# Another order of calls on four engines in a hybrid attention and feed-forward block

## The chip, the cores and the metric

The kernel runs on 8 cores of one Trainium2 chip, as one program on all of them; no core talks to another. The metric is the device time of the slowest core, in microseconds (us): 264.08 us as the median of two runs (263.51 to 264.66). The trace below is of one more execution, which took 263.52 us, and shows its slowest core, core 3.

## The reference

One layer of a streaming encoder on 1024 tokens of width 1024, all in float32:

```
h   = RMSNorm(x);  z = h @ W_in  -> [A: q | k | v][B: c_q | c_kv | k_rope][gate_A | gate_B]
y_A = attention in a window of 128 tokens, 8 query heads, 2 key heads of 64, ALiBi, sinks, QK-norm
y_B = latent attention: q = norm(c_q) @ w_uq, k and v = norm(c_kv) @ w_ukv, 8 heads,
      rotary part shared by the heads, QK-norm, chunk-causal over all earlier tokens
m   = sigmoid(gate_A) * (y_A @ W_branch_A) + sigmoid(gate_B) * (y_B @ W_branch_B)
x   = x + m @ W_out
x   = x + relu(RMSNorm(x) @ W_ff1)^2 @ W_ff2
```

## The kernel before

**Tiling.** Each core owns 128 queries (one token tile) and computes everything for these alone. The keys and values of branch B are needed for all 8 token tiles, so every core computes the latent c_kv of all 1024 tokens, its own tile first (tile 0), its halo of branch A in tile 1.

**Units.** All large weights come as 106 units of 128x1024 float32 (512 KB): 0 to 7 for q, k, v, c_q; 8 and 9 (w_uq) for the queries of B; 10 to 25 for the two gates (`gate_unit(0)` to `(15)`); 26 to 29 branch A; 30 to 33 branch B; 34 to 41 W_out; 42 to 73 W_ff1; 74 to 105 W_ff2. A unit is a chain over four engines: SyncE loads it (`unit_load`, L494); ScalarE rounds it, times a gain, to a high part in one of 4 buffers (`split_hi`, L692); VectorE subtracts for the low part, in place of the raw weights (`split_lo`, L1405 and L1407); TensorE makes the products high x high, high x low and low x high (`unit`, L1042), six matmuls of 128x512 in all for most units. The high part of unit u waits until TensorE has used unit u - 4, and a load waits until its slot's last unit was used (9 slots early, 18 late).

**The latent tiles of B.** For token tile n: SyncE loads the tile of x transposed (`x_load`) and in its natural form (`x_nat_load`, waits for the square of tile n - 2 on ScalarE); TensorE makes c_kv and k_rope in full float32 (`z_tile`, L1071); ScalarE reads them and sums squares (`z_read`, `z_squares`); TensorE transposes c_kv (`ckv_transpose`); ScalarE and VectorE split it (`ckvT_high`, `ckvT_low`); TensorE makes keys and values (`kv_tile`, L1094); ScalarE copies and squares the keys (`k_square`); VectorE reads the values (`v_read`, L1519) and sums the squares (`key_sum`); GpSimd makes the scales by powers (`token_scales`, `key_scales`, L572); VectorE scales and rotates the keys (`key_scale`, `key_rope`, L1548); TensorE transposes them (`key_transpose`, L1051); ScalarE reads them into `kT` (`kT_read`). `z_tile(n)` waits for `ckvT_low(n - 2)`, as its PSUM bank holds that transpose.

**Stages in time.** Start and tiles 0 to 2 to 18.5 us; units 0 to 7 to 33 us; then to about 105 us the middle stage, in which the other latent tiles, the gate units and branch A's attention alternate on TensorE; the attention of branch B to 142 us (per head: `probs_b_transpose`, `scores_b` of a later head, `values_b`, with the softmax of a head on VectorE, `row_max`, and ScalarE, `exp_b`); the branches' products and the merge to 155 us (`merged_transpose`, `mT_high`, `mT_low`, `out_unit`); W_out and the feed-forward to 258.5 us; then the last store.

**What sets the order.** No scheduler: each engine runs the calls in the order in which its block makes them, and meets the others at semaphores. So a call that waits holds up all that is behind it on its engine, and SyncE's loads wait in line too. All SyncE loads go through one queue. The order before comes from loops over the tile n and the head h, with exceptions by number.

**Functions of ScalarE.** Sines early, then the exponentials of both softmaxes (`exp_table` fetches their table ahead), at the end of the attention the sigmoid of the gates (`gate_sigmoid`, L879). A table load is put ahead of an activation whose function is not in the table that is loaded; copies and squares need none.

## Time and profile before

| what | value |
|---|---|
| median of the runs | 264.08 us (2 runs) |
| profiled execution, its time | 263.52 us |
| span of its slowest core (3) | 261.7 us; the cores 260.2 to 261.7 us |
| TensorE busy | 250.2 us (96%), 1300 matmuls |
| VectorE, ScalarE, GpSimd busy | 213.4 us (82%), 200.1 us (76%), 72.5 us (28%) |
| bytes from HBM | 66.76 MB, 257 GB/s over the span |
| chain that ended last | TensorE 75%, VectorE 9%, GpSimd 6%, issue 4%, DMA 3%, ScalarE 2% |

The span is the time from the first to the last instruction on a core; what lies around it, 1.8 us here, belongs to the execution's time too. TensorE's busy time counts each matmul to its modelled end: matmuls overlap, so consecutive starts of a 128x512 matmul lie closer together than its duration, and an idle time that the profile shows is shorter than what the next start was late by.

### The profile page before, as it was taken

The page shows a single profiled execution, that of the slowest core. Times are in us where ns is not written, and L with a number is a line of the kernel's source. Part 1 is how long each engine was busy: PE and PEld are TensorE (multiplying, and loading weights), DVE is VectorE, ACT ScalarE, POOL GpSimd, SP SyncE. Part 2 cuts the span into 40 slices and gives each one's busy share as a digit, 9 for nine tenths or more (in the row PEclk, how much of TensorE's full clock was granted, in tenths as well). Part 3 has the DMA queues.
Part 4 walks back from the last instruction along what each step waited for, and adds up shares of the span by engine and source line. Part 5 has one row for each costly group of instructions (what it writes and reads, how often), then busy time and mean ns, then how long its engine had stood idle before and what let it go on. Part 6 is the DMA issues. An engine that isn't in the chain of part 4 may idle for free.

```text
span 261.7 us, 3760 instructions; the slowest of 8 cores (260.2 to 261.7 us)
## 1 busy us (share of the span) xinstructions
PE 250.2 (96%) x1300; PEld 206.8 (79%) x1300; DVE 213.4 (82%) x286; ACT 200.1 (76%) x291; POOL 72.5 (28%) x116
## 2 busy tenths in 40 slices
PE   6799999998999999999999989999999999999995
PEld 6698876777889888499998768787888888888883
DVE  1339887978998699987867998996989898988882
ACT  3159777998889886967765667889999989777760
POOL 1883948898898452000000000000000000000000
PEclk9999999999999999999999999999999999999999
DMA  6999999999859874697035899999999999999002
GB/s 175 290 337 327 317 309 322 320 298 343 285 162 291 281 252 142 168 297 259 0 98 152 239 290 300 307 344 332 344 340 332 307 319 340 336 339 332 16 1 80
DMA packets 19491, 67.53 MB, mean 258 GB/s; under 512 B 2440, under 2 KB 2954, under 8 KB 19342
## 3 DMA queue, kind: packets, MB, share of 16 engines
q1 hardware_dynamic: 19024, 67.18, 80.1%
q8 instruction: 10, 0.16, 0.2%
q10 hardware_dynamic: 448, 0.12, 0.2%
q14 instruction: 9, 0.07, 0.1%
HBM read 66.76 MB, written 0.52 MB: 257 GB/s over the span
## 4 chain that ended last, share of the span: by engine, by line
PE 75%; DVE 9%; POOL 6%; issue 4%; DMA 3%; ACT 2%; SPq 0%; DVEq 0%; POOLq 0%; ACTq 0%
PE PS L1042 49%; PE PS L1051 7%; PE PS L1242 5%; PE PS L1071 5%; PE PS L1226 4%; DMA xT<-in_x_all 3%; POOL k_scale L572 2%; DVE w_lo L1405 2%; PE PS L1094 2%; DVE w_lo L1407 2%; ACT w_hi L692 1%; POOL c_to_x L641 1%; PE PS L1175 1%; POOL qk_scale L572 1%; PE PS L1173 1%
## 5 line engine op out<-in xcount | busy, mean ns | idle before, releaser
L1407 DVE SCALAR_TENSOR_TENSOR w_lo<-raw,w_first,w_hi 128x1024 fp32r<-128x1024 f32 (+1 forms) x57 | 70.7, 1276 | 7.3 <-ACT w_hi L692 7.3
L692 ACT ACTIVATE w_hi<-raw,w_first 128x1024 fp32r<-128x1024 f32 (+2 forms) x58 | 63.9, 1131 | 5.4 <-PE PS L1042 2.7
L1405 DVE TENSOR_TENSOR w_lo<-raw,w_hi 128x1024 fp32r<-128x1024 f32 x48 | 57.7, 1222 | 5.9 <-ACT w_hi L692 5.9
L692 ACT ACTIVATE w_hi<-raw 128x1024 fp32r<-128x1024 f32 x48 | 50.0, 1057 | 11.4 <-PE PS L1042 11.1
L1071 PE MATMUL PS<-w_first,xT 128*128 128x160 f32 x128 | 22.8, 342 | 2.8 <-DMA xT<-in_x_all 2.8
L1071 PEld LDWEIGHTS PS<-w_first,xT 128*128 128x128 f32 x128 | 21.5, 224 | 3.5 <-issue 3.5
L1042 PE MATMUL PS<-w_hi,x2T_hi 128*128 128x512 f32 x64 | 20.6, 403 | 0.0
L1042 PE MATMUL PS<-w_lo,x2T_hi 128*128 128x512 f32 x64 | 20.2, 397 | 0.1
L1042 PE MATMUL PS<-w_hi,uT_hi 128*128 128x512 f32 x64 | 20.3, 397 | 0.0
L1042 PE MATMUL PS<-w_lo,uT_hi 128*128 128x512 f32 x64 | 20.1, 396 | 0.0
L1042 PE MATMUL PS<-w_hi,x2T_lo 128*128 128x512 f32 x64 | 20.1, 395 | 0.0
L1042 PE MATMUL PS<-w_hi,uT_lo 128*128 128x512 f32 x64 | 20.0, 394 | 0.0
L1042 PE MATMUL PS<-w_hi,hT_hi 128*128 128x512 f32 (+1 forms) x56 | 17.6, 407 | 0.0
L1042 PE MATMUL PS<-w_lo,hT_hi 128*128 128x512 f32 (+1 forms) x56 | 16.5, 384 | 0.6 <-DVE w_lo L1407 0.6
L1242 PEld LDWEIGHTS PS<-v_nat,pT 128*128 128x128 f32 x128 | 15.5, 192 | 1.3 <-ACT pT L871 0.7
L1042 PE MATMUL PS<-w_hi,hT_lo 128*128 128x512 f32 (+1 forms) x56 | 16.0, 378 | 0.0
L1242 PE MATMUL PS<-v_nat,pT 128*128 128x64 f32 x128 | 15.3, 272 | 0.0
L1042 PEld LDWEIGHTS PS<-w_lo,x2T_hi 128*128 128x128 f32 x64 | 11.9, 188 | 3.4 <-DVE w_lo L1407 0.6
L1042 PEld LDWEIGHTS PS<-w_lo,uT_hi 128*128 128x128 f32 x64 | 12.0, 188 | 3.0
L572 POOL TENSOR_TENSOR k_scale<-k_ms,minus_half 128x8 f32<-128x8 f32 x8 | 14.2, 1771 | 0.7
L1042 PEld LDWEIGHTS PS<-w_hi,uT_lo 128*128 128x128 f32 x64 | 12.0, 188 | 2.9
L1042 PEld LDWEIGHTS PS<-w_hi,x2T_lo 128*128 128x128 f32 x64 | 12.0, 188 | 2.9
(244 smaller groups left out, 497.8 us busy)
## 6 DMA issues: line engine op xcount, KB each, us to landing
raw<-in_w SPq DMA_DIRECT2D x64, 512.0 KB, 7.7
raw<-in_wg SPq DMA_DIRECT2D x16, 512.0 KB, 11.7
raw<-in_wq SPq DMA_DIRECT2D x8, 512.0 KB, 13.2
x_nat<-in_x_tokens SPq DMA_DIRECT2D x8, 512.0 KB, 10.5
raw<-in_wo SPq DMA_DIRECT2D x8, 512.0 KB, 9.1
xT<-in_x_all SPq DMA_DIRECT2D x7, 512.0 KB, 13.2
raw<-in_wa SPq DMA_DIRECT2D x4, 512.0 KB, 10.6
raw<-in_wb SPq DMA_DIRECT2D x4, 512.0 KB, 4.6
```

What stands on the lines that cost most here:

```text
L572: return pool.tensor_tensor(out, in_, minus_half[0:in_.shape[0], 0:in_.shape[1]], ALU.pow)
L641: pool.tensor_scalar(c_to_x[:, c], c_ms, cx_scale[:, n, 0:1], cx_scale[:, n, 1:2], ALU.mult, ALU.mult).then_inc(c_to_x_ready, 1)
L692: act.activation(w_hi[u % HI_RING][:, start:w], raw[s][:, start:w], ACT.Copy, scale=1.0 if g is None else g).then_inc(hi_done, 1)
L1042: ins = pe.matmul(out, sides[low_side], w[:, c], start=first and n == 0, stop=last and n == 2)
L1051: ins = pe.transpose(out_of(i), tile, ident[0:k, 0:k])
L1071: ins = pe.matmul(PS[:, z_bank(n), 0:CR], xT[n % 3][:, k, :], w_ckv[k], start=k == 0, stop=k == KD - 1)
L1094: ins = pe.matmul(out, a, w[:, c], start=i == 0, stop=i == 2)
L1173: pe.matmul(out, pt_own[:, g, :], kva_own[:, 1, n, :], start=g == 0, stop=False, skip_group_check=True)
L1226: ins = pe.matmul(out, q, k[:, c], start=i == 0, stop=i == len(products) - 1)
L1242: ins = pe.matmul(PS[:, 6, h * V_DIM:(h + 1) * V_DIM], pT[h % 2][:, k, :], v_nat[:, k, h * V_DIM:(h + 1) * V_DIM], start=k == 0, stop=k == ...
L1405: dve.tensor_tensor(w_lo[s][:, 0:w], raw[s][:, 0:w], hi, ALU.subtract).then_inc(unit_ready, 1)
L1407: dve.scalar_tensor_tensor(out=w_lo[s][:, 0:w], in0=raw[s][:, 0:w], scalar=g, in1=hi, op0=ALU.mult, op1=ALU.subtract).then_inc(unit_ready, 1)
```

## The change

It writes the order of calls on SyncE, ScalarE, TensorE and VectorE out, call by call, in another order. GpSimd's loop is written out too, in the order that it had. No call is added or dropped, no shape, buffer or size changes. One wait moves: `branch_unit(26)`, the first of branch A, now waits for the split of y_A by itself, as it now comes ahead of the first `probs_b_transpose`, which held that wait for it.

- TensorE: `z_tile(3)`, `z_tile(4)` and `z_tile(5)` come earlier (ahead of `kv_tile(1)`, ahead of `key_transpose(0)`, and after two gate units), the gate units later: units 2 to 6 of them then stand close together, with `kv_tile(3)` and `key_transpose(2)` between them. In the attention of B, `branch_unit(26)` stands behind `scores_b(1)` and `branch_unit(27)` behind `scores_b(7)`, where both stood with heads 6 and 7; scores and values come in pairs of heads.
- SyncE: `x_load(3)` ahead of unit 9, `x_load(4)` ahead of unit 10, `x_load(5)` ahead of unit 13; the masks and the gates' bias behind unit 18.
- ScalarE: in the same sense; `gate_sigmoid` comes ahead of `exp_b(7)`, where it came behind it; `split_hi(29)` and `split_hi(30)` ahead of `exp_b(5)`.
- VectorE: in the same sense; `mT_low(0)` comes ahead of `split_lo(35)`, where it came behind it.
- In the feed-forward, the second and third `u_transpose` (and their reads) move three units back: from behind `ff1_unit(20)` and `ff1_unit(28)` to behind `ff1_unit(23)` and `ff1_unit(31)`; `x2_transpose(1)` moves one unit forward.

The diff, cut to its core: the lines that stay and those that are added (the loops that they replace are those of the kernel above).

```diff
@@ block.sync @@
             x_nat_load(0)
             unit_load(8)
+            x_load(3)
+            key_positions_load()
             unit_load(9)
             x_nat_load(1)
+            x_load(4)
             unit_load(10)
             unit_load(11)
+            unit_load(12)
+            x_nat_load(2)
+            x_load(5)
+            unit_load(13)
+            unit_load(14)
+            unit_load(15)
+            x_nat_load(3)
+            unit_load(16)
+            unit_load(17)
+            x_nat_load(4)
+            x_load(6)
+            unit_load(18)
+            bias_load()
             mask_loads()
+            unit_load(19)
+            x_nat_load(5)
+            unit_load(20)
+            x_load(7)
+            unit_load(21)
+            unit_load(22)
+            unit_load(23)
+            x_nat_load(6)
+            x_nat_load(7)
...
@@ block.scalar @@
             z_read(2)
             split_hi(2)
             split_hi(3)
             split_hi(4)
             split_hi(5)
+            split_hi(6)
+            z_squares(2)
+            ckvT_high(1)
             sines()
             split_hi(7)
             wkv_high()
             x_square(0)
             cq_read()
             kva_read()
             cqT_high()
+            split_hi(8)
+            k_square(0)
             split_hi(9)
+            x_square(1)
+            k_square(1)
+            ckvT_high(2)
+            z_read(3)
+            z_squares(3)
             split_hi(10)
             qb_read()
             split_hi(11)
+            ckvT_high(3)
+            z_squares(4)
+            split_hi(12)
+            kT_read(0)
+            x_square(2)
+            halo_scales()
+            k_square(2)
+            query_squares()
+            split_hi(13)
+            split_hi(14)
+            kT_read(1)
+            split_hi(15)
+            k_square(3)
+            x_square(3)
+            z_read(4)
+            split_hi(16)
+            z_squares(5)
+            split_hi(17)
+            kT_read(2)
+            ckvT_high(4)
+            z_read(5)
+            qaT_read()
+            x_square(4)
+            kaT_read()
+            split_hi(18)
+            k_square(4)
+            ckvT_high(5)
+            kT_read(3)
+            window_values()
+            exp_table()
+            qT_read()
+            split_hi(19)
+            x_square(5)
+            z_read(6)
+            z_squares(6)
+            split_hi(20)
+            exp_a(0)
+            kT_read(4)
+            k_square(5)
+            ckvT_high(6)
+            split_hi(21)
+            pt_own_read(0)
+            split_hi(22)
+            split_hi(23)
+            x_square(6)
+            z_read(7)
+            z_squares(7)
+            k_square(6)
+            ckvT_high(7)
+            kT_read(5)
+            split_hi(24)
+            x_square(7)
+            split_hi(25)
+            q_high()
+            exp_a(1)
+            k_square(7)
+            kT_read(6)
+            split_hi(26)
+            pt_own_read(1)
+            split_hi(27)
+            split_hi(28)
+            kT_read(7)
             yAT_high()
             exp_b(0)
+            k_high(3)
+            exp_b(1)
+            pT_read(0)
+            k_high(4)
+            exp_b(2)
+            pT_read(1)
+            k_high(5)
+            exp_b(3)
+            pT_read(2)
+            k_high(6)
+            exp_b(4)
+            pT_read(3)
+            split_hi(29)
+            k_high(7)
             split_hi(30)
+            exp_b(5)
+            pT_read(4)
+            exp_b(6)
+            pT_read(5)
+            gate_sigmoid()
+            exp_b(7)
+            pT_read(6)
+            pT_read(7)
             split_hi(31)
             yBT_high()
+            split_hi(32)
+            split_hi(33)
+            split_hi(34)
+            split_hi(35)
             mT_high(0)
...
@@ branch_unit @@
 
-                if u == U_B:
+                if u == U_A:
+                    pe.wait_ge(yAT_ready, 1)
+                elif u == U_B:
...
@@ block.tensor @@
+            qkc_unit(0)
+            ckv_transpose(1)
+            qkc_unit(1)
+            qkc_unit(2)
+            qkc_unit(3)
+            qkc_unit(4)
+            qkc_unit(5)
+            qkc_unit(6)
+            qkc_unit(7)
+            ckv_transpose(2)
             cq_transpose()
             kv_tile(0)
+            z_tile(3)
+            kv_tile(1)
             uq_unit(0)
             uq_unit(1)
+            z_tile(4)
+            ckv_transpose(3)
+            key_transpose(0)
+            kv_tile(2)
+            gate_unit(0)
+            gate_unit(1)
+            z_tile(5)
+            key_transpose(1)
+            gate_unit(2)
+            kv_tile(3)
+            gate_unit(3)
+            gate_unit(4)
+            gate_unit(5)
+            key_transpose(2)
+            gate_unit(6)
+            ckv_transpose(4)
+            qa_transpose()
+            ckv_transpose(5)
+            gate_unit(7)
+            ka_transpose()
+            kv_tile(4)
+            key_transpose(3)
+            z_tile(6)
+            qb_transpose()
+            gate_unit(8)
+            scores_a(0)
+            kv_tile(5)
+            gate_unit(9)
+            ckv_transpose(6)
+            key_transpose(4)
+            z_tile(7)
+            probs_a_transpose(0)
+            gate_unit(10)
+            kv_tile(6)
+            values_a(0)
+            gate_unit(11)
+            ckv_transpose(7)
+            key_transpose(5)
+            gate_unit(12)
+            scores_a(1)
+            first_scores()
+            kv_tile(7)
+            gate_unit(13)
+            key_transpose(6)
+            gate_unit(14)
+            probs_a_transpose(1)
+            gate_unit(15)
+            values_a(1)
+            key_transpose(7)
+            yA_transpose()
             scores_b(0)
             scores_b(1)
+            branch_unit(26)
+            probs_b_transpose(0)
+            scores_b(2)
+            values_b(0)
+            probs_b_transpose(1)
+            scores_b(3)
+            scores_b(4)
+            probs_b_transpose(2)
+            values_b(1)
+            values_b(2)
+            probs_b_transpose(3)
+            scores_b(5)
+            scores_b(6)
+            probs_b_transpose(4)
+            values_b(3)
+            values_b(4)
+            probs_b_transpose(5)
+            scores_b(7)
+            branch_unit(27)
+            probs_b_transpose(6)
+            values_b(5)
+            probs_b_transpose(7)
+            values_b(6)
+            values_b(7)
+            branch_unit(28)
             yB_transpose()
+            branch_unit(29)
+            branch_unit(30)
+            branch_unit(31)
+            branch_unit(32)
             merged_transpose(0)
+            branch_unit(33)
             out_unit(0)
             out_unit(1)
...
+            ff1_unit(0)
+            x2_transpose(1)
+            ff1_unit(1)
...
+            ff1_unit(23)
+            u_transpose(1)
+            ff1_unit(24)
...
+            ff1_unit(31)
+            u_transpose(2)
...
@@ block.vector @@
             split_lo(6)
+            ckvT_low(1)
             split_lo(7)
             wkv_low()
+            q_read()
+            cqT_low()
+            window_squares()
+            split_lo(8)
+            v_read(0)
+            key_sum(0)
             key_distance()
             split_lo(9)
             rotate_key(0)
+            ckvT_low(2)
+            key_scale(0)
+            key_rope(0)
+            key_sum(1)
+            score_gains()
+            v_read(1)
             split_lo(10)
             split_lo(11)
+            split_lo(12)
+            own_sums()
+            ckvT_low(3)
+            rotate_key(1)
+            key_scale(1)
+            key_rope(1)
+            key_sum(2)
+            v_read(2)
+            split_lo(13)
+            split_lo(14)
+            rotate_key(2)
+            split_lo(15)
+            query_sums()
+            key_scale(2)
+            key_rope(2)
+            key_sum(3)
+            split_lo(16)
+            scale_own()
+            split_lo(17)
+            ckvT_low(4)
+            v_read(3)
+            rotate_key(3)
+            rotate_query()
+            key_scale(3)
+            key_rope(3)
+            split_lo(18)
+            key_sum(4)
+            ckvT_low(5)
+            gate_bias(0)
+            v_read(4)
+            rotate_key(4)
+            key_scale(4)
+            key_rope(4)
+            split_lo(19)
+            scores_a_bias(0)
+            split_lo(20)
+            v_read(5)
+            key_sum(5)
+            ckvT_low(6)
+            rotate_key(5)
+            split_lo(21)
+            pt_halo_read(0)
+            key_scale(5)
+            key_rope(5)
+            yA_read(0)
+            split_lo(22)
+            key_sum(6)
+            ckvT_low(7)
+            v_read(6)
+            rotate_key(6)
+            split_lo(23)
+            scores_a_bias(1)
+            key_scale(6)
+            key_rope(6)
+            split_lo(24)
+            first_row_max()
+            key_sum(7)
+            split_lo(25)
+            rotate_key(7)
+            pt_halo_read(1)
+            v_read(7)
+            key_scale(7)
+            key_rope(7)
+            split_lo(26)
+            yA_read(1)
+            gate_bias(1)
             row_max(0)
             yAT_low()
             row_max(1)
             q_low()
+            pT_read(0)
+            k_low(3)
+            row_max(2)
+            k_low(4)
+            pT_read(1)
+            row_max(3)
+            split_lo(27)
+            pT_read(2)
+            k_low(5)
+            row_max(4)
+            k_low(6)
+            pT_read(3)
+            row_max(5)
+            k_low(7)
+            pT_read(4)
+            row_max(6)
+            pT_read(5)
+            row_max(7)
+            split_lo(28)
+            pT_read(6)
+            split_lo(29)
+            pT_read(7)
             split_lo(30)
             yB_read()
             gate_a(0)
             split_lo(31)
             yBT_low()
+            gate_a(1)
             split_lo(32)
             split_lo(33)
             gate_b(0)
             split_lo(34)
+            mT_low(0)
             split_lo(35)
             gate_b(1)
             split_lo(36)
             split_lo(37)
+            mT_low(1)
...
```

## Rows read from the trace of the kernel before

**Rows 1.** The profile's page: busy time and share of each engine.
```profile
PE 250.2 (96%) x1300; PEld 206.8 (79%) x1300; DVE 213.4 (82%) x286; ACT 200.1 (76%) x291; POOL 72.5 (28%) x116
```

**Rows 2.** Windows: stretch, its us; busy us of PE, PEld, DVE, ACT, POOL; clock; DMA.
```profile
33.00:70.00 37.00, 34.57 (x191) 27.89 (x190) 30.98 (x66) 31.57 (x63) 29.95 (x43) 1.00 1.00 320
70.00:105.00 35.00, 34.75 (x212) 29.73 (x211) 31.58 (x65) 29.36 (x61) 21.89 (x34) 1.00 0.68 220
105.00:142.00 37.00, 36.35 (x249) 31.33 (x249) 29.18 (x39) 27.26 (x37) 0.00 (x0) 1.00 0.55 167
142.00:155.00 13.00, 12.07 (x55) 8.96 (x54) 12.57 (x15) 8.23 (x9) 0.00 (x0) 1.00 0.84 244
155.00:258.50 103.50, 103.30 (x464) 82.90 (x462) 90.91 (x83) 85.46 (x86) 0.00 (x0) 1.00 0.85 278
```

**Rows 3.** Waits of PE: waiting instruction <- releaser: us, times, longest.
```profile
PE PS L1042 <- DVE mT_lo L1661: 0.8, 1, 0.8
PE PS L1051 <- DVE k_nat L1548: 0.7, 1, 0.7
PE PS L1051 <- ACT probs L864: 0.6, 1, 0.6
PE PS L1042 <- DVE w_lo L1407: 0.6, 1, 0.6
PE PS L1051 <- ACT cq_nat L771: 0.5, 1, 0.5
PE PS L1051 <- DVE kva_halo L1490: 0.4, 1, 0.4
PE PS L1051 <- DVE a_nmax L1573: 0.2, 1, 0.2
```

**Rows 4.** Timeline of PE, gate unit 1 and a latent tile: start, us, instructions, idle before.
```profile
40.66 0.62 PE L1042 MATMUL PS<-w_hi,hT_lo 128*128 128x512 f32 x2
41.12 0.73 PE L1042 MATMUL PS<-w_hi,hT_hi 128*128 128x512 f32 x2
42.44 0.73 PE L1042 MATMUL PS<-w_lo,hT_hi 128*128 128x512 f32 x2 [0.59 <-DVE w_lo L1407]
...
44.35 2.34 PE L1071 MATMUL PS<-w_first,xT 128*128 128x160 f32 x16
```

**Rows 5.** DVE by form: xcount | busy us, mean ns | idle before.
```profile
L1407 DVE SCALAR_TENSOR_TENSOR w_lo<-raw,w_first,w_hi 128x1024 fp32r<-128x1024 f32 x55 | 68.7, 1286 | 7.1 <-ACT w_hi L692 7.1
L1479 DVE TENSOR_REDUCE qk_ss<-sq_own 128x10 f32<-128x640 f32 x1 | 0.8, 801 | 0.0
```

**Rows 6.** Timeline of ACT at the end of B's attention.
```profile
132.92 1.21 ACT L864 ACTIVATE probs<-PS,b_bias,qb_scale 128x1024 f32<-128x1024 f32 x1 [2.22 <-DVE b_bias L1604]
134.72 1.28 ACT L879 ACT_TABLE_LOAD   x1
136.01 1.91 ACT L879 ACTIVATE gate<-gate 128x2048 f32<-128x2048 f32 x1
```

**Rows 7.** ACT by form, as rows 5: the read of transposed probabilities.
```profile
L871 ACT ACTIVATE pT<-PS 128x512 f32<-128x512 f32 x8 | 4.7, 588 | 0.2 <-PE PS L1051 0.2
```

**Rows 8.** Timeline of PE in that attention: one head.
```profile
112.95 1.05 PE L1051 MATMUL PS<-small,probs 128*128 128x128 f32 x8
115.23 1.89 PE L1242 MATMUL PS<-v_nat,pT 128*128 128x64 f32 x16
116.96 1.04 PE L1051 MATMUL PS<-small,probs 128*128 128x128 f32 x8
```

**Rows 9.** Timeline of ACT: high parts of units 10 and 11, after their loads.
```profile
37.56 1.15 ACT L692 ACTIVATE w_hi<-raw,w_first 128x1024 fp32r<-128x1024 f32 x1 [0.41 <-DMA raw<-in_wg]
39.91 1.15 ACT L692 ACTIVATE w_hi<-raw,w_first 128x1024 fp32r<-128x1024 f32 x1 [0.50 <-DMA raw<-in_wg]
```

**Rows 10.** Timeline of DVE in the merge.
```profile
148.92 2.35 DVE L1405 TENSOR_TENSOR w_lo<-raw,w_hi 128x1024 fp32r<-128x1024 f32 x2
151.19 0.68 DVE L1661 TENSOR_TENSOR mT_lo<-PS,mT_hi 128x512 fp32r<-128x512 f32 x1
```

More of the change, by code:

```diff
@@ L539, in _ @@
             x_load(2)
-            for u in range(U_QKC, U_UQ):
-                unit_load(u)
-                if u == 3:
-                    key_positions_load()
+            unit_load(0)
+            unit_load(1)
+            unit_load(2)
+            unit_load(3)
+            unit_load(4)
+            unit_load(5)
+            unit_load(6)
+            unit_load(7)
             wkv_load()
@@ L566, in _ @@
+            store(0)
+            store(1)
+            store(2)
             sp.wait_ge(out_written, 16 * len(OUT_PARTS))
@@ L1013, in _ @@
+            split_hi(40)
+            split_hi(41)
+            split_hi(42)
+            split_hi(43)
             x2T_high(0)
-            split_hi(U_FF1 + 2)
-            split_hi(U_FF1 + 3)
-            split_hi(U_FF1 + 4)
+            split_hi(44)
+            split_hi(45)
+            split_hi(46)
             x2T_high(1)
-            for u in range(U_FF1 + 5, N_UNITS):
-                split_hi(u)
-                if u in (U_FF1 + 9, U_FF1 + 10):
-                    x2_square(u - U_FF1 - 9)
-                n = u - 3 - U_FF1
-                if n % KD == 0 and 1 <= n // KD <= 4:
-                    relu(n // KD - 1)
-                    relu_square(n // KD - 1)
-                if n % KD == 5 and 1 <= n // KD <= 4:
-                    uT_high(n // KD - 1)
+            split_hi(47)
@@ new lines, in _ @@
+            split_hi(48)
+            split_hi(49)
+            split_hi(50)
+            split_hi(51)
+            x2_square(0)
+            split_hi(52)
+            x2_square(1)
+            split_hi(53)
+            relu(0)
+            relu_square(0)
+            split_hi(54)
+            split_hi(55)
+            split_hi(56)
+            split_hi(57)
+            split_hi(58)
+            uT_high(0)
+            split_hi(59)
+            split_hi(60)
+            split_hi(61)
+            relu(1)
@@ new lines, in _ @@
+            relu_square(1)
+            split_hi(62)
+            split_hi(63)
+            split_hi(64)
+            split_hi(65)
+            split_hi(66)
+            split_hi(67)
+            split_hi(68)
+            split_hi(69)
+            uT_high(1)
+            relu(2)
+            relu_square(2)
+            split_hi(70)
+            split_hi(71)
+            split_hi(72)
+            split_hi(73)
+            split_hi(74)
+            split_hi(75)
+            split_hi(76)
+            split_hi(77)
@@ new lines, in _ @@
+            uT_high(2)
+            relu(3)
+            relu_square(3)
+            split_hi(78)
+            split_hi(79)
+            split_hi(80)
+            split_hi(81)
+            split_hi(82)
+            uT_high(3)
+            split_hi(83)
+            split_hi(84)
+            split_hi(85)
+            split_hi(86)
+            split_hi(87)
+            split_hi(88)
+            split_hi(89)
+            split_hi(90)
+            split_hi(91)
+            split_hi(92)
+            split_hi(93)
@@ L1353, in _ @@
+            gate_unit(12)
[10 more added lines that the diff above has]
+            yA_transpose()
             scores_b(0)
             scores_b(1)
-            for h in range(B_HEADS):
-                probs_b_transpose(h)
-                if h + 2 < B_HEADS:
-                    scores_b(h + 2)
-                else:
-                    branch_unit(U_A + h + 2 - B_HEADS)
-                values_b(h)
```

472 lines of the change are left out of this document (251 added, 221 removed).

## The prediction

> **What bounds the kernel now.** I read the page first: TensorE is busy 96% of the span, VectorE 82%, ScalarE 76% [rows 1]. A pure change of order can take only idle time from TensorE. So the windows by stage come next: TensorE lacks 2.4 us of 37 in the first half of the middle stage, 0.3 of 35 in the second, 0.7 in the attention of B, 0.9 in the merge, 0.2 in the feed-forward [rows 2]. Then its waits, of which these stages have eight: 0.8, 0.7, 0.6, 0.6, 0.5, 0.4 and two of 0.2 us [rows 3], 4.0 us in all. The timeline shows that a wait costs more than its idle time, as matmuls overlap: dense, a pair of 128x512 matmuls follows the last after 0.46 us, so that a unit of six takes 1.40 us; about the wait of gate unit 1 it was 1.32 us, 0.86 more, for an idle time of 0.59 [rows 4]. I put 0.2 us on top of each wait: 5.6 us for the eight. That is 2.1% of the time, and all that can be won between 33 and 155 us; start, feed-forward and the last store keep their order but for a few calls (at the start, `hT_low(0)` fits ahead of `wckv_scale(1)`, whose load lands after it).
>
> **What goes.**
> - Gate unit 1's wait for its low part (0.6 us) follows from the loads: units 10 and 11 were rounded as soon as they landed [rows 9]. Now two latent tiles, `kv_tile(2)` and `key_transpose(0)` stand ahead of the gate units: two times 2.3 us [rows 4], 1.4 (six matmuls of 128x512 too) and some 0.9 (eight transposes of 128x128, as in rows 8), 6.6 us with the overlaps taken off, while unit 10's load is only two tiles of x later in the queue: 2 x 512 KB at 320 GB/s, 3.3 us. Gone.
> - `key_transpose(2)` (k_nat, 0.7) waited for GpSimd's powers by way of VectorE. GpSimd keeps its order; TensorE now comes to it behind gate units 3 to 5, by my following of the queues 0.4 us after it is ready. Gone. `key_transpose(6)` (a_nmax, 0.2) and a transpose waiting for squares (0.2) go alike.
> - The q transposes of A (kva_halo, 0.4) stand one gate unit further back; at most 0.1 is left.
> - `cq_nat` (0.5) stays: the same ScalarE copies follow the last of units 0 to 7. `ckv_transpose(2)`, 0.1 us, now runs inside it.
> - The first wait for probabilities (0.6): `branch_unit(26)`, 1.40 us of needed work, now fills it; its operand is split ahead of `row_max(1)` on VectorE, so it is there.
> - `mT_low(0)` (0.8) stood behind two low parts, 2.35 us [rows 10]; now behind one, 1.2 us earlier. Gone but for 0.1.
>
> Idle time 0.6 + 0.7 + 0.2 + 0.2 + 0.4 + 0.6 + 0.8 = 3.5 us, 7 x 0.2 for the overlaps, less the two 0.1 left, plus the 0.1 inside `cq_nat`'s wait: **4.8 us won**.
>
> **What comes.** The waits of the new order are worked out by following each queue with the durations of the trace; the trace of before shows none of them, so each is bounded by nothing and twice its size.
> - `z_tile(5)` needs `ckvT_low(3)`, which VectorE does behind `split_lo(10)` to `(12)` and the sums of the window: 3 x 1.20 (1.29 less the overlap of starts), 0.9 and 0.3 [rows 5], 4.8 us after `v_read(1)`. TensorE has `kv_tile(2)` and two gate units after it, 4.3 us. **0.5 late**, and the three gate units behind it with it.
> - `key_transpose(3)` behind the rotation of the query on VectorE, and `key_transpose(4)` behind the bias of A's scores, which starts only when `split_lo(19)` is done: 0.2 each.
> - `probs_a_transpose(1)` behind ScalarE's `exp_a(1)`, `k_square(7)` and `kT_read(6)`: 0.2. `yA_transpose` behind `split_lo(26)`, then `yA_read(1)`: 0.3.
> - `values_b(4)`: ScalarE has `split_hi(29)`, `k_high(7)` and `split_hi(30)` ahead of `exp_b(5)`: 0.2.
> - `gate_sigmoid` now stands ahead of `exp_b(7)`. The sigmoid needed a table load of 1.28 us after the exponentials [rows 6], so I count a second one for going back. From the end of `probs_b_transpose(5)`: the read 0.59 and 0.1 to hand over [rows 7], load 1.28, sigmoid 1.91, load 1.28, exponentials 1.21 [rows 6], 6.4 us. TensorE has meanwhile a score and a transpose (2.28), values (1.73) [rows 8] and a unit (1.5): 5.5 us. **0.9 late** at `probs_b_transpose(7)`; values of heads 6 and 7, yB and branch B are behind it.
>
> In the trace the load is followed at once: it starts at 134.72, the sigmoid at 136.01, 1.29 us in all [rows 6]. The Trainium skill (ScalarE: Activation LUTs, What ACT_TABLE_LOAD costs) gives about 2.66 us for each switch to another set, as a drain goes with the load, and asks (Table sets: the hidden batching unit) for all calls of one set before the next; that speaks against this change, and by that figure the wait would be 3.7 us and the median 264.5, an estimate from that page. The row decides for 1.29.
>
> Sum of the new waits: 0.5 + 0.2 + 0.2 + 0.2 + 0.3 + 0.2 + 0.9 = **2.5 us**.
>
> **At no cost:** the loads of x moved ahead of units (the queue is full at 320 GB/s from 33 to 70 us either way [rows 2], and every load in front of a unit is one less behind it); SyncE's line behind `x_nat_load(4)` (tile 6, unit 18, bias, masks), as the square that it waits for comes at 48 us and their first use at 66 by the same following; `unit_load(24)` on behind `x_nat_load(7)`, used 15 us later; the `u_transpose`s three units back, as the feed-forward needs `uT` only a block later, and TensorE lacks 0.2 us of 103.5 there [rows 2]. If that cover is gone, the burst `uT_high`, `relu`, `relu_square` on ScalarE (3 us, with about 0.5 to spare over the four units that are split ahead) costs a few tenths, twice.
>
> **Sum.** -4.8 + 2.5 = -2.3 us: the profiled execution's 263.5 becomes 261.2. The median of the runs lies 0.56 above that execution, so **261.7 us** for a median. With the new waits at zero 259.3, at twice their size 264.3.
>
> **Rivals.**
> - *VectorE becomes the bound.* It is busy 62.6 of 72 us between 33 and 105 [rows 2], and each new wait but three is its queue. What it is late by is passed on from tile to tile; then the net gain ahead of the attention (five waits, 2.0 less 0.1 and 1.0 of overlaps, less 1.4 new) of 1.6 us is lost: 263.3. For: its rows. Against: it idles 7.1 us ahead of low parts [rows 5], since units come late; that goes.
> - *Everything closes.* The waits at nought, 259.3. For: VectorE and ScalarE idle 3 to 6 us in each half of the middle stage [rows 2]. Against: the second table load.
> - *No second load*, if the set that has the sigmoid also has the exponential: the wait of 0.9 goes, 260.8. Nothing in the trace tells, as no exponential follows the sigmoid there.
> - *Slower: the loads.* The place is `gate_unit(0)` to `(2)`. Units 10 and 11 were rounded 2.35 us apart [rows 9], not 1.6. If three or more loads take that long once x tiles 3 and 4 stand ahead, unit 10 lands near 42 us and unit 12 near 47, ScalarE's queue (`qb_read`, `kT_read`, the squares) stands behind them, and each us is one us on TensorE. It decides from 2.3 us of such delay, where nothing is won; at 3.3 us it gives 261.7 + 3.3 = 265.0, slower than before. Against: the slack of 3.3 us above, and that the queue's mean from 33 to 70 us is 1.6 [rows 2].
> - *Each switch of tables costs as much again as its load*, by the engine running empty about it: 2 x 1.28 us more, 264.3. Against it: the 1.29 us of rows 6. The section of the Trainium skill named above states such a cost.
>
> **How the numbers follow.** Forecast 0.45; everything closes 0.17; no second load 0.10; VectorE 0.13; loads 0.10; drains 0.05. The range from 259.0 to 264.6 holds the forecast with its bounds and most of the rivals; beyond it are parts of the first and of the loads. A gain over 2% (under 258.8) needs more than all the new waits at zero: 0.06. Over 2% slower (over 269.4) needs two mishaps: 0.03. Within 2%, which is about what a measurement of this kernel can tell from no change: 0.91.
>
> **What would show it.** In the changed profile: no wait of TensorE for `mT_lo`, for `w_lo` near 41 us, or ahead of the first `probs_b_transpose`; `branch_unit(26)` in that place; TensorE's wait at `z_tile(5)` for `ckvT_lo`; two table loads near 130 us with `exp_b(7)` behind them and a wait of about 0.9 us for `probs`; `out_unit(0)` starting near 150 and not 151.9 us; the feed-forward as long as before. I am wrong if ScalarE's high parts of units 10 to 12 wait for DMA longer than the 0.4 and 0.5 us of rows 9, if the sigmoid brings no second load, or if GpSimd's powers, whose times scatter, hold up `key_transpose` again.

## The result: 2.9% slower

The changed kernel takes 272.16 us (median of eleven executions), the kernel before 264.08 us beside it (ten); the ratio is 1.0293, 95% interval 1.0247 to 1.0339. (Ratios, which are what is compared below, leave out executions in which a whole die, four of the cores, ran at a lower clock, such as the 280.87 us among the ten of the kernel before.) Forecast were 261.7 us and a range of 259.0 to 264.6: the result is outside it, on the other side.

The profiled execution took 271.99 us. The first thing to see is that its eight cores, which run the same program, are no longer alike: before, they took 260.2 to 261.7 us. The spans and mean granted clocks of the changed kernel's cores:

```profile
core 0: 270.2 us, clock 0.966
core 1: 264.8 us, clock 0.966
core 2: 260.4 us, clock 0.987
...
core 6: 259.5 us, clock 1.000
core 7: 264.4 us, clock 0.981
```

On core 6 the new order is 0.7 us better than the best core of before. Core 0 is 10.7 us behind it, and the time is that of the slowest core. Its page (busy us by engine, then the granted clock in 40 slices of 6.8 us), to be read against [rows 1]:

```profile
PE 257.0 (95%) x1300; PEld 213.0 (79%) x1300; DVE 212.8 (79%) x286; ACT 202.2 (75%) x292; POOL 74.0 (27%) x116
...
PEclk9999999999999799999985699999999999999999
```

TensorE is busy 6.8 us longer with the same 1300 matmuls, and the clock falls in two places, after 88 us and from 138 to 153 us. ScalarE has one instruction more, 292 against 291 [rows 1]: the second table load. By stage on core 0 (columns as in [rows 2]):

```profile
105.00:142.00 37.00, 35.22 (x230) 29.96 (x228) 27.92 (x37) 26.91 (x37) 0.00 (x0) 0.96 0.52 171
...
142.00:155.00 13.00, 13.00 (x53) 11.63 (x53) 5.89 (x9) 3.78 (x5) 0.00 (x0) 0.58 0.14 40
```

In the last stretch TensorE is always busy, at a mean clock of 0.58. It is not late for lack of work: for most of the stretch it works at half speed. What stood ahead of that, in TensorE's waits on core 0 (as [rows 3]; four of 0.2 to 0.4 us and those of the start left out):

```profile
...
PE PS L1271 <- DVE k_nat L1875: 1.9, 1, 1.9
PE PS L1271 <- ACT probs L975: 1.7, 1, 1.7
...
PE PS L1291 <- ACT junk L825: 0.9, 1, 0.9
PE PS L1393 <- DVE pt_halo L1905: 0.6, 1, 0.6
PE PS L1379 <- ACT kT L851: 0.5, 1, 0.5
...
```

The waits for `mT_lo`, for the first `probs`, for `w_lo` near 41 us, for `kva_halo` and for `a_nmax` are gone. (Sizes of waits for which no row stands below are read from the timeline: by how much the next instruction started later than the pace of its kind.) In their place stands a wait of 1.7 us for `probs` at `probs_b_transpose(7)`. ScalarE's timeline there shows why (start, us, instruction; the counterpart of [rows 6]):

```profile
132.61 0.60 ACT L982 ACTIVATE pT<-PS 128x512 f32<-128x512 f32 x1 [1.04 <-PE PS L1271]
133.23 1.28 ACT L990 ACT_TABLE_LOAD   x1
134.52 1.93 ACT L990 ACTIVATE gate<-gate 128x2048 f32<-128x2048 f32 x1
136.47 1.28 ACT L975 ACT_TABLE_LOAD   x1
137.76 1.20 ACT L975 ACTIVATE probs<-PS,b_bias,qb_scale 128x1024 f32<-128x1024 f32 x1
138.87 0.19 ACT L975 ACTIVATION_READ_ACCUMULATOR probs<-PS,b_bias,qb_scale 128x1 f32 x1
138.96 0.58 ACT L982 ACTIVATE pT<-PS 128x512 f32<-128x512 f32 x1
```

and TensorE's:

```profile
136.07 1.90 PE L1462 MATMUL PS<-v_nat,pT 128*128 128x64 f32 x16
139.64 1.94 PE L1271 MATMUL PS<-small,probs 128*128 128x128 f32 x8 [1.67 <-ACT probs L975]
```

Two things are to be seen. TensorE goes on at 139.64, not when the exponential ends (139.06) but when the last line of ScalarE ends (139.54), which is `pT_read(6)`. And the eight transposes behind the wait take 1.94 us where [rows 8] have 1.05. The granted clock of core 0 in steps of 4 us (busy us, matmuls, clock, DMA):

```profile
134.00:138.00 4.00, 3.97 (x30) 1.00 0.72 240
138.00:142.00 4.00, 2.36 (x12) 0.65 0.43 156
142.00:146.00 4.00, 4.00 (x21) 0.50 0.00 0
146.00:150.00 4.00, 4.00 (x16) 0.50 0.00 0
150.00:154.00 4.00, 4.00 (x15) 0.64 0.43 118
```

0.50 is the lower of the clock's two levels, 1.2 instead of 2.4 GHz. What it costs is read against core 6, which kept the clock: from the transposes behind the wait to the first product of branch B's units, on core 0 (the first of them stands above)

```profile
153.58 0.63 PE L1262 MATMUL PS<-w_hi,yBT_hi 128*128 128x512 f32 x2
```

and on core 6

```profile
134.98 1.06 PE L1271 MATMUL PS<-small,probs 128*128 128x128 f32 x8 [1.68 <-ACT probs L975]
...
142.86 0.73 PE L1262 MATMUL PS<-w_hi,yBT_hi 128*128 128x512 f32 x2
```

Core 0 takes 13.94 us for what core 6 does in 7.88: 6.1 us more. The other 4.7 of the 10.7 us between the two cores were lost before this wait ended (139.64 against 134.98), 1.9 of them at `key_transpose(3)` (`k_nat` above) and 1.6 at half clock behind `values_a(0)` (`pt_halo` above). Cores 1 and 7 are at half clock for about 10 us behind the wait, 5 us of time; the other five wait just as long (1.82 to 1.84 us) and keep the clock.

### The profile page after: what moved, and what is told of

Its sections match the earlier page's. It is cut to its first block, busy times and chain, and to the rows that moved or that the text cites. A ratio compares the mean times of both kernels' runs of the same rounds, so it can differ in the third digit from the quotient of the medians.

```text
span 270.2 us, 3762 instructions; the slowest of 8 cores (259.5 to 270.2 us)
## 1 busy us (share of the span) xinstructions
PE 257.0 (95%) x1300; PEld 213.0 (79%) x1300; DVE 212.8 (79%) x286; ACT 202.2 (75%) x292; POOL 74.0 (27%) x116
## 4 chain that ended last, share of the span: by engine, by line
PE 67%; DMA 9%; ACT 7%; DVE 6%; POOL 5%; issue 4%; SPq 1%; DVEq 0%; ACTq 0%; POOLq 0%
PE PS L1262 43%; PE PS L1271 7%; DMA x_nat<-in_x_tokens 7%; PE PS L1462 6%; PE PS L1291 4%; PE PS L1446 4%; DMA xT<-in_x_all 3%; DVE w_lo L1734 1%; POOL k_scale L675 1%; ACT sc_a L944 1%; PE PS L1314 1%; POOL cx_ms L740 1%; DVE sc_a L1894 1%; ACT w_hi L803 1%; DVE w_lo L1732 1%
## 5 line engine op out<-in xcount | busy, mean ns | idle before, releaser
L1291 PE MATMUL PS<-w_first,xT 128*128 128x160 f32 x128 | 21.8, 331 | 2.9 <-DMA xT<-in_x_all 2.0
L1291 PEld LDWEIGHTS PS<-w_first,xT 128*128 128x128 f32 x128 | 20.4, 214 | 4.4 <-issue 4.3
L1462 PEld LDWEIGHTS PS<-v_nat,pT 128*128 128x128 f32 x128 | 18.1, 227 | 0.6 <-issue 0.5
L1462 PE MATMUL PS<-v_nat,pT 128*128 128x64 f32 x128 | 18.3, 309 | 0.0
L1262 PE MATMUL PS<-w_hi,hT_hi 128*128 128x512 f32 (+1 forms) x56 | 16.9, 394 | 0.0
L1262 PEld LDWEIGHTS PS<-w_hi,x2T_hi 128*128 128x128 f32 x64 | 11.7, 188 | 3.0 <-DVE x2T_lo L2001 0.4
```

Of the source, the lines that this page charges most:

```text
L1262: ins = pe.matmul(out, sides[low_side], w[:, c], start=first and n == 0, stop=last and n == 2)
L1291: ins = pe.matmul(PS[:, z_bank(n), 0:CR], xT[n % 3][:, k, :], w_ckv[k], start=k == 0, stop=k == KD - 1)
L1462: ins = pe.matmul(PS[:, 6, h * V_DIM:(h + 1) * V_DIM], pT[h % 2][:, k, :], v_nat[:, k, h * V_DIM:(h + 1) * V_DIM], start=k == 0, stop=k == ...
```

## Experiments

Theory A: the wait made by `gate_sigmoid`'s place takes the clock from some cores, and the slowest core pays. Rivals: B, the new grouping of heads loses the clock by itself; C, the order ahead of the attention does. Thin work, in the expectations, is transposes and matmuls of 64 columns. "Half clock" counts cores of eight in a run's one profiled execution.

**1. The sigmoid put back.**

```diff
-gate_sigmoid()
 exp_b(7)
 pT_read(6)
+gate_sigmoid()
 pT_read(7)
```

> The changed kernel with one call put back: gate_sigmoid behind exp_b(7) and pT_read(6), where it was before. Theory A (the second table load makes TensorE wait 1.8 us at probs_b_transpose(7), and that wait, in a stretch of transposes and 64-column values, is what takes the granted clock to its half level until about 150 us on some cores): the wait for probs is gone, ScalarE has one table load fewer (291 instructions, as before), no core is at the half clock between 135 and 155 us, 260.5 to 263 us. Theory B (the new grouping of heads, two heads' values with no scores between, loses the clock by itself): the wait is gone, the clock still falls, 268 to 271 us. Theory C (what costs is ahead of the attention: the wait at values_a(0) and the half clock at 88 us of core 0): 268 to 270 us, the half clock at 85 to 92 us stays.

Measured: 1.0034 (1.0002 to 1.0066). No core at half clock from 130 to 152 us; two cores still after the wait at `values_a(0)`, of which this is one (core 7, clock in the sixth place):

```profile
84.00:96.00 12.00, 11.40 (x57) 0.86 0.66 234
130.00:152.00 22.00, 21.57 (x148) 1.00 0.38 116
```

Moving one call back takes 2.6 of the 2.9% away. B falls. C's place is real, but small. The time, some 265.3 us, is 2 us over the upper end of what A gave: the head of the order, from tile 3 to A's output, is not the gain that the forecast made of it.

**2. The kernel before with the sigmoid ahead of `exp_b(7)`.**

```diff
 for h in range(B_HEADS):
+    if h == B_HEADS - 2:
+        gate_sigmoid()
     if h + 1 < B_HEADS:
         exp_b(h + 1)
     pT_read(h)
...
-    if h == B_HEADS - 2:
-        gate_sigmoid()
```

> The kernel before with one call moved: gate_sigmoid ahead of exp_b(7). By following its queues the read of head 6 comes behind sigmoid and exponentials, so that TensorE waits some 1.8 us at values_b(6), right behind branch unit 26. Theory A in its wide form (a wait of 1.8 us at the end of the attention is enough to lose the clock): 268 to 272 us, half clock from there to about 150 us on some cores. Theory A in its narrow form (the wait must stand in thin work), theory B (the grouping) and theory C (ahead of the attention): the wait alone, 264.1 + 1.8 = 265.9 us, no half clock.

Measured: 1.0123 (1.0085 to 1.0161), some 3.2 us. TensorE waits 1.78 to 1.80 us at `values_b(6)`, as worked out, and six cores are then at half clock, but five of them for 3 to 4 us and one for 7. Core 7 (the values after the wait take 3.10 where 1.9 are usual):

```profile
135.17 0.63 PE L1042 MATMUL PS<-w_hi,yAT_lo 128*128 128x512 f32 x2
137.43 3.10 PE L1242 MATMUL PS<-v_nat,pT 128*128 128x64 f32 x16 [1.63 <-ACT pT L871]
```

One moved call makes the wait and loses the clock in the old grouping too, so A holds in its wide form (the time, 267.7 us by the ratio, is just under the 268 to 272 that it gave). But the half clock lasts 3 to 7 us and not 10 to 14, which suggests that the order about the wait matters for its length.

**3. Branch unit 27 right ahead of the wait.**

```diff
-branch_unit(27)
 probs_b_transpose(6)
 values_b(5)
+branch_unit(27)
 probs_b_transpose(7)
```

> The changed kernel with branch unit 27 moved from ahead of probs_b_transpose(6) to right ahead of probs_b_transpose(7), behind values_b(5). ScalarE's chain is the same, so the wait of 1.8 us for probs stays, but six matmuls of 128x512 stand right ahead of it in place of transposes and values. Theory A wide (the length of the wait counts) and theory B (grouping): as the changed kernel, 270 to 273 us. Theory A narrow (thin work on both sides of the wait is needed): fewer cores at the half clock, 263 to 267 us. Theory C: 270 to 272 us.

Measured: 1.0126 (1.009 to 1.0162). The wait is 1.75 to 1.76 us; one core is at half clock behind it, for 10 us. Neither expectation is met cleanly: the time, 267.7 us by the ratio, lies between A narrow and A wide, and on the one core where the clock does fall it is gone as long as in the changed kernel, with the same work behind the wait.

**4. Sigmoid last, halo read first.**

```diff
 # ScalarE
-gate_sigmoid()
 exp_b(7)
 pT_read(6)
 pT_read(7)
+gate_sigmoid()
 # VectorE
-split_lo(21)
 pt_halo_read(0)
+split_lo(21)
```

> The changed kernel with two edits: gate_sigmoid behind pT_read(7), so that no read of the last head waits for it, and on VectorE pt_halo_read(0) ahead of split_lo(21), for the wait of 0.76 us at values_a(0). Theory A: both waits gone, no half clock in either place, 259.5 to 261 us, 3 to 4.5 us faster than before. Theory B: half clock between 135 and 155 us on some cores, 267 to 270 us. Theory C: 260 to 262 us, and more than 3 us faster than with the sigmoid alone put back.

Measured: 0.9982 (0.9954 to 1.0009), no difference from before. No core at half clock in either place; against experiment 1 1.4 us are won, for 0.58 us at `values_b(7)` and 0.75 at `values_a(0)` that are gone. Five cores take 257.7 to 258.5 us, better than any core in the profile of before (260.2); the others 260.4 to 263.7, held up at `z_tile(4)`, at `key_transpose(3)` (2.0 us on three cores, 0.25 on the rest) and, on core 1, by half clock at 44 to 47 us behind its wait at `z_tile(4)`.

**5. Copies in the sigmoid's place.** Is it the table, or only the time?

```diff
-gate_sigmoid()
+for n in (2048, 2048, 560): gate[:, 0:n] = copy(gate[:, 0:n])
 exp_b(7)
 pT_read(6)
 pT_read(7)
+gate_sigmoid()
```

> The changed kernel with gate_sigmoid behind pT_read(7), and in its old place three copies of the gates onto themselves (2048, 2048 and 560 columns, about 4.5 us by the sigmoid's rate), which change nothing and need no table: as long as table load, sigmoid and table load were (4.47 us). If TensorE's wait is what takes the clock: a wait of 1.7 to 1.9 us at probs_b_transpose(7) and half clock behind it on two to four cores of eight, 269 to 272 us. If the table loads or the sigmoid themselves had a part in it: the same wait and no half clock, about 265.8 us (the changed kernel with the sigmoid behind, measured, had no wait).

Measured: 1.0278 (1.0248 to 1.0308), as the changed kernel. The copies take 4.55 us, the wait is 1.62 us on every core, and behind it three cores are at half clock for 3, 10 and 14 us. TensorE of core 1:

```profile
138.11 1.94 PE L1280 MATMUL PS<-small,probs 128*128 128x128 f32 x8 [1.46 <-ACT probs L976]
139.84 6.93 PE L1471 MATMUL PS<-v_nat,pT 128*128 128x64 f32 x32
```

The table loads and the sigmoid have no part in it but their time. That each load takes 1.28 us, and the next activation follows at once, refutes the rival that a switch costs twice its load. The Trainium skill (ScalarE: Activation LUTs, What ACT_TABLE_LOAD costs) puts a switch at some 2.66 us; the two loads here, with 1.29 us from start to next start, do not bear that out, and the measurement decides.

**6. Shorter copies,** 2048 and 1600 columns, else as 5.

> As the kernel with three copies, but with two of 2048 and 1600 columns, some 3.5 us: a wait of 0.8 to 0.9 us at probs_b_transpose(7), the size that the prediction gave. If the clock is lost in proportion to the wait: half clock on one or two cores there, 266 to 269 us. If a wait this short is borne: none of eight cores at half clock between 130 and 155 us, 265 to 266.5 us, and the prediction would have held with its own size of the wait but for what comes ahead of the attention.

Measured: 1.011 (1.0074 to 1.0147). The wait came out at 0.54 us and not 0.85, and no core is at half clock behind it:

```profile
140.60 1.07 PE L1280 MATMUL PS<-small,probs 128*128 128x128 f32 x8 [0.38 <-issue]
```

(1.07 us for eight transposes: full clock.) In the profile, what makes the two slowest cores slow lies in the head: core 0 lost the clock at 43 to 47 and at 71 to 74 us, core 3 at 70 to 73, behind waits of 2.0 to 2.3 us at `z_tile(4)` and `key_transpose(3)`. That all of the 1.1% come from there is not shown, as the same head measured 1.0034 in experiment 1. So a wait of 0.54 us was borne; whether 0.9 us would have been isn't settled. Without the long wait (experiment 1) the time still lies just above the forecast's upper end of 264.6 us, though its interval reaches below that.

**7. Old head, new tail.** The order before up to A's output; from `exp_b(0)`, `scores_b(0)` and `row_max(0)` on the order of experiment 4.

> The order before up to A's output on all engines, and from B's attention on the changed order with gate_sigmoid behind pT_read(7). It keeps the fill of the first wait for probabilities by branch_unit(26) and the early mT_low(0), by the prediction 0.6 + 0.8 + 0.4 of overlaps - 0.1 = 1.7 us: 264.4 - 1.7 = 262.7 us, no core at half clock. If the new grouping of heads costs something of its own, 264 us or more. If the head of the changed order was worth what the prediction says (1.6 us more), this is slower than the kernel with both edits on the changed order would be without its scattered waits (258 us on its quiet cores).

Measured: 0.9946 (0.9925 to 0.9967), 1.4 us faster than before, forecast 1.7. All cores take 259.9 to 261.3 us; none is at half clock behind 40 us. This version beats both kernels. And it splits the rest: with the same tail, the new head (experiment 4) is 0.36% or 0.95 us worse than the old one, where the forecast had 1.6 us better. The two intervals overlap a little, so the loss is barely clear of noise; a gain of 1.6 us is excluded.

**8. and 9. The square of x behind,** to free `z_tile(4)`: on the kernel of 4 (first), and on that of 10 (second), where also `k_square(1)` goes ahead of the square.

```diff
 k_square(0)
+ckvT_high(2)
 split_hi(9)
-x_square(1)
-k_square(1)
-ckvT_high(2)
 z_read(3)
 z_squares(3)
+x_square(1)      # second: behind k_square(1)
+k_square(1)
```

> The kernel with the sigmoid last and the halo read first, and on ScalarE one more edit: ckvT_high(2) ahead of split_hi(9), and z_read(3) and z_squares(3) ahead of x_square(1), which waits for its load (x_nat of tile 1, landed at 37.8 to 40.2 us). If that load behind the moved loads of x is what holds z_tile(4): its wait of 0.3 to 2 us shrinks to those cores where its own tile of x lands late, 262 to 263.5 us. If it is the tile of x itself: same as without the edit, 264 us, with z_tile(4) waiting for DMA.

> As the one with key_transpose(3) later, and on ScalarE ckvT_high(2) ahead of split_hi(9), and x_square(1) behind z_squares(3) and k_square(1), so that the load of x_nat(1), which lands at 37 to 40 us, holds up nothing of tile 3 nor the keys of tile 1. If that load is what z_tile(4) waits for: its wait goes on the cores where its own tile of x is there by 39.5 us, 261.5 to 262.5 us. If it is the tile of x: no change. If tile 1's scales, now 1 to 2 us later on GpSimd, come late for v_read(1), which stands ahead of split_lo(10): gate_unit(0) waits for its low part, 263 to 265 us.

No time of either is compared, as only one execution (264.66 us, of the second) is of the kind that the ratios count. Their traces agree, though: `z_tile(4)` no longer waits, and `kv_tile(2)` behind it does, 1.8 to 2.0 us in the first and 2.6 us on all cores of the second, where five cores then are at half clock for 3 to 4 us. VectorE of the second, core 1:

```profile
45.74 0.75 DVE L1846 TENSOR_SCALAR v_nat<-PS,cx_scale 128x512 f32<-128x512 f32 x1 [1.73 <-POOL cx_scale L675]
```

`v_read(1)` waits for tile 1's scales, which wait for the square. The wait was moved, not removed: the load of x_nat(1), now behind that of x tile 3, is needed by then on either path. How it shows in the changed kernel, ScalarE on core 5:

```profile
37.79 0.94 ACT L803 ACTIVATE w_hi<-raw,w_first 128x768 fp32r<-128x768 f32 x1 [1.23 <-DMA raw<-in_wuq]
39.36 1.06 ACT L809 ACTIVATE x_nat<-x_nat 128x1024 f32<-128x1024 f32 x1 [0.62 <-DMA x_nat<-in_x_tokens]
```

and `z_tile(4)` on TensorE, same core:

```profile
42.34 2.41 PE L1291 MATMUL PS<-w_first,xT 128*128 128x160 f32 x16 [1.40 <-ACT junk L825]
```

The row names ScalarE's squares, which end last before it; what the kernel waits for there is `ckvT_low(2)` on VectorE, whose high part stands in ScalarE's line behind that square:

```profile
41.91 0.29 DVE L1753 TENSOR_TENSOR ckvT_lo<-PS,ckvT_hi 128x128 fp32r<-128x128 f32 x1 [1.44 <-ACT ckvT_hi L834]
```

**10. Keys of tile 3 later,** on the kernel of 4.

```diff
 kv_tile(4)
-key_transpose(3)
 z_tile(6)
-qb_transpose()
+key_transpose(3)
 gate_unit(8)
-scores_a(0)
+qb_transpose()
 kv_tile(5)
+scores_a(0)
```

> The kernel with the sigmoid last and the halo read first, with two more moves on TensorE: key_transpose(3) and qb_transpose each behind the call that followed them (z_tile(6), gate_unit(8)), and scores_a(0) behind kv_tile(5). If the 2.05 us that key_transpose(3) waited on three cores of eight (0.25 us on the others) is GpSimd's chain of powers running late, the 2.1 us of z_tile(6) now cover it: no wait there on any core, nor for qT at scores_a(0) (0.25 to 0.4 us); what is left ahead of the attention is z_tile(4) (0.7 to 2 us on four cores), 262 to 263 us. If the wait moves along with the call instead (a queue of VectorE or ScalarE that stands behind TensorE), 264 us as without the moves.

Measured: 1.0069 (1.0042 to 1.0096), slower than without the moves. The second expectation has the mechanism, and is 2.6 us short on the time. The wait moved to `gate_unit(8)`: 2.07 us on three cores, 0.64 on the others, and `key_transpose(4)` got a new one of 1.0. VectorE, core 7:

```profile
67.33 0.69 DVE L1851 TENSOR_TENSOR k_nat<-k_nat,k_scale 128x512 f32<-128x512 f32 x1 [0.67 <-POOL k_scale L675]
...
70.27 1.27 DVE L1885 SCALAR_TENSOR_TENSOR gate<-PS,cx_scale,gate 128x1024 f32<-128x1024 f32 x1
```

`gate_unit(8)` waits for `gate_bias(0)` (the second line), which stands on VectorE behind `key_scale(3)` (the first), which waits for GpSimd's power. GpSimd's chain is what is late, on some cores and not on others; why that is so was not tried.

**11. A wait in dense work.** On the kernel of 7, deep in the feed-forward:

```diff
+for n in (1024, 1024, 1024, 512): gate[:, 0:n] = max(gate[:, 0:n], gate[:, 0:n])   # VectorE
 split_lo(92)
```

> The order before up to A's output and the mended tail (measured 0.9946 of before), with four maxima of the gates with themselves (3 x 1024 and 512 columns, 4.1 us by VectorE's rates, which change nothing) ahead of split_lo(92), deep in the second half of the feed-forward. VectorE is about 2.4 us ahead there, so TensorE should wait once, some 1.7 us, with nothing but matmuls of 128x512 before and behind. If the length of the wait alone decides (it did at the end of the attention on three of eight cores with 1.6 to 1.8 us): half clock behind it on some cores, 267 us or more. If thin work about the wait is needed too: no core at half clock, 263 + 1.7 to 2 = 265 us.

Measured: 1.0124 (1.0077 to 1.0171), against 0.9946 without. The wait is 2.22 us on all cores, longer than worked out since the maxima took 4.47 us. Six cores then are at half clock, each for 3 to 4 us. Core 1:

```profile
238.00:240.00 2.00, 0.85 (x4) 0.99 1.00 340
240.00:242.00 2.00, 2.00 (x6) 0.50 0.15 55
242.00:244.00 2.00, 2.00 (x7) 0.66 0.00 0
244.00:246.00 2.00, 2.00 (x10) 1.00 0.00 0
```

Thin work is not needed for the fall. What is left to explain is the length: 3 to 4 us here and 10 to 14 in the changed kernel.

**12. Unit 27 behind the wait,** on the kernel of 5, with copies of 2048 and 1240 columns so that the wait stays.

```diff
-branch_unit(27)
 probs_b_transpose(6)
 values_b(5)
 probs_b_transpose(7)
+branch_unit(27)
 values_b(6)
```

> As the kernel with three copies in the sigmoid's place (wait of 1.62 us at probs_b_transpose(7), half clock for 5 to 14 us behind it on three of eight cores, 1.0278 of before), but branch unit 27 moved from ahead of probs_b_transpose(6) to right behind probs_b_transpose(7), and copies of 2048 and 1240 columns, 1.4 us shorter, so that the wait stays about 1.6 us. If the work behind a wait sets how long the half clock lasts (in the feed-forward, with nothing but matmuls of 128x512 behind the wait, it lasted 3 to 4 us on six of eight cores): again some cores, but for 3 to 6 us each, 267 to 268.5 us. If it is only the wait: as with the three copies, 271 to 272 us.

Measured: 1.0126 (1.0049 to 1.0203) against 1.0278. The wait is the same, 1.64 us on every core; two cores lose the clock, for 3 to 4 us each. Core 6:

```profile
136.00:138.00 2.00, 1.33 (x9) 0.84 0.65 266
138.00:140.00 2.00, 2.00 (x6) 0.50 0.00 0
140.00:142.00 2.00, 2.00 (x16) 0.81 0.29 43
```

With the same wait, and six matmuls of 128x512 close behind it, the clock came back early; with transposes and the 32 narrow matmuls of `values_b(6)` and `(7)` behind it, it came back only in units 28 and 29 on two of the three cores hit in experiment 5. The other executions agree: in each of experiment 5's four the lowest mean clock of a core is 0.954 to 0.967, here 0.978 to 0.985.

**Put together,** in ratios to before: old head and mended tail 0.9946; with the new head 0.9982; with the two short waits 1.0034; with the sigmoid ahead of `exp_b(7)`, the changed kernel, 1.0293. Of its 2.9%, 2.6 are that one call.

## Where the prediction was wrong

**The step that failed** is the price of a new wait. The sum takes the wait at `probs_b_transpose(7)` at its own length, 0.9 of the 2.5 us, and lets the work behind it run at its old pace, without a reason; "A pure change of order can take only idle time from TensorE" is the same step. In the kernel before that holds, with a granted clock of 1.00 in every stage [rows 2]. Here the wait cost core 0 its 1.84 us and 6.1 more at half clock, and TensorE's busy time rose from 250.2 to 257.0 us. Nothing in the sum, the bounds ("nothing and twice its size") or the rivals held a wait that slows the work behind it, and no rival for slower had its place there at such a price. The one that came nearest, each switch of tables at twice its load (0.05, 264.3 us), had the place and the wrong mechanism.

**The mis-sized term** is that wait itself: 0.9 forecast, 1.84 measured. The chain of read, load, sigmoid, load and exponential was right in each duration (0.60, 1.28, 1.93, 1.28, 1.20), but ended one call too soon: `probs_b_transpose(7)` writes the banks that `pT_read(6)` empties, and waits for it as well; that read stands behind `exp_b(7)`, 0.58 and 0.1 more. The rest is TensorE's side, which took 5.2 us (132.58 to 137.80) for the 5.5 put there. The profile's row names the exponential, as it names only one of several releasers; the times of the lines show the other.

**One core for eight.** The sum is that of one core, and the time is that of the slowest. On the four cores that kept the clock from 33 us to the last store the new order gave spans of 259.5 to 261.9 us, with 1.8 around them 261.3 to 263.7, beside a forecast of 261.7. But in every execution that the ratio counts, the slowest core is one with a mean clock of 0.953 to 0.975 (in the profile, cores that lost none behind the start have 0.987 or 1.000).

**The head.** Forecast were 1.6 us of gain; experiments 4 and 7 show a loss of some 0.95 even with the halo read mended. The gains came (the waits for `w_lo`, the keys of tile 2, `kva_halo` and `a_nmax` are gone; `cq_nat` stayed at 0.4), and so did new waits that the following of the queues missed:
- `values_a(0)`, 0.75 us on every core, as `pt_halo_read(0)` stands behind `split_lo(21)`: not in the sum, and followed by half clock on two cores.
- `z_tile(4)`, 0.3 to 1.6 us on five cores. This is the rival of late loads, at another place than named: not the units, 10 to 12, but unit 9 and x_nat(1), which stand right behind the load of x tile 3. "At no cost: the loads of x moved ahead of units" is the sentence that fails.
- `key_transpose(3)`, 0.2 forecast: 0.2 or less on seven cores, 2.05 on core 0, by GpSimd's powers, as the last line of "what would show it" allowed.
- `probs_a_transpose(1)` 0.62 for 0.2; `scores_a(0)` 0.3 to 0.4 on seven cores, not in the sum. Smaller than forecast: `z_tile(5)` 0.2 for 0.5, `key_transpose(4)` and `values_b(4)` none. As forecast: `yA_transpose` 0.27.

**What held.** The tail: no wait ahead of the first transposes, `mT_low(0)` down to 0.19, 1.4 us won in experiment 7 for 1.7 forecast. The moves in the feed-forward, put at no cost, came with 0.2 us more from `out_unit(0)` to the last unit's last products (106.08 us on core 6, 105.88 before). The second table load came, so the rival without it falls. "Everything closes" falls too; VectorE as the bound was half right, at `values_a(0)`.

## To carry to other kernels

Before a call is put ahead of another on a busy engine, follow every semaphore of the instruction that will wait, the buffers that it overwrites among them. Then ask not only how long TensorE waits but what stands behind the wait: a unit of wide matmuls or a run of transposes and narrow ones; and look at the granted clock of every core, not at the slowest core's waits alone. A short function of another table belongs behind the last call of the first table, where its loads meet no wait.

## What the hardware showed that was not expected

- Behind waits of 1.6 to 2.2 us the granted clock fell to its half level on one to six of eight cores (the changed kernel, experiments 2, 3, 5, 11, 12), behind one of 2.6 us on five (9). Waits of 2.0 us at `key_transpose(3)` took it from none of the eight cores that had them in 1 and 3 together, and from two of four in 6. A wait of 0.54 us at `probs_b_transpose(7)` took it from none (6), one of 0.75 us ahead of the narrow `values_a(0)` from two (the changed kernel and 1) or none (6). Which of eight cores with the same wait are hit changes from run to run; what decides it stays open.
- How long the half level lasts goes with the work behind the wait: 3 to 4 us on all eight cores hit with units of 128x512 close behind (11, 12), 10 to 14 us on six of the seven hit with transposes and matmuls of 64 columns there (changed kernel, 3, 5), 3 us on the seventh.
- With the same order of loads, ScalarE's square of x_nat(1), which waits for its load, started at 36.98 us on core 6 and at 39.36 on core 5 of the changed kernel: an order of loads that just fits on one core is late on another.
